# VectorE prepares the decode queries, the factors of c and the new keys at gate unit 2 instead of gate unit 5

## The chip, the cores and the metric

The kernel runs on all 8 cores of one Trainium2 chip. Each core runs the same program on its own tokens: 64 of the 512 prompt positions and one of the 8 decode sequences (4 new tokens, 2048 cached ones). No core waits for another. The metric is the device time of the slowest core, in microseconds (us).

## The reference, cut to what matters

One layer of a hybrid decoder, all in float32. For the change only the projections and the attention matter:

```
z = rms_norm(x) @ w_in          # u, q, k, v, f_logit, gate_ssm, gate_att
q, k = rms_norm per head(q), rms_norm per head(k)
c = cumsum(log_sigmoid(f_logit + b_f))
prompt:  p = softmax(q k^T * scale + c_q - c_k, causal);   y = p v
decode:  s_past = q k_past^T * scale + r_past + c_new
         s_new  = q k_new^T  * scale + c_new_q - c_new_k
         y = softmax([s_past, s_new]) [v_past; v]
merged = sigmoid(gate_ssm) * (y_ssm @ w_br_ssm) + sigmoid(gate_att) * (y_att @ w_br_att)
```

Behind it follow the output projection and a SwiGLU feed-forward network.

## The kernel before, in words

**Units.** The weights are cut into units of 128x1024 values (512 KB). SyncE's queue loads them in one fixed order into a ring of slots; a slot is loaded again when TensorE has used the unit that lay in it. Every float32 product is made of three: ScalarE rounds a unit to its high part (`hi_to`, line 493), VectorE computes the rest, raw minus high (`lo_to`, line 508), and TensorE multiplies high weights by the high and the low part of the activations (lines 518 and 519) and low weights by the high part (line 522). Here "hi(n)" and "lo(n)" are these two steps for unit n. In the stretch that concerns us there are four slots for high parts, so hi(n) waits until unit n-4 has been used.

**Stages.** First come 48 units: 32 of the window (u, k, v of all tokens, line 532) and 16 of q between them. Then follow the 88 units of `REST_ORDER`, which begins with 27 gate units, numbered 0 to 26 here (eight make one 68x512 piece of the gates). Between the gate units the rest of the attention is done. After these 88 come the units of the GLU, of both branch projections, of the output and of the feed-forward network.

**VectorE's order by hand.** VectorE executes a list that is written out by hand. For gate unit k it does first what is placed at step k, and last `lo_to(...)`, which makes lo(k+4). So the place of a piece of work in this list decides which lo parts it stands ahead of:

- step 0: lo(4)
- step 1: the norm of the eighth key head (`norm_key(HEADS - 1)`: line 1916, a reciprocal, and line 1917), then lo(5)
- steps 2, 3, 4: lo(6), lo(7), lo(8)
- step 5: the preparation (lines 2064 to 2087), then lo(9)
- step 6: the copy of c's factors `c_row` (line 2090), then lo(10)
- step 7: the softmax of the first head pair begins (lines 2099 to 2102), then lo(11)
- step 9: the division of the first pair (lines 2108 and 2109)

**The preparation.** `k_new` gets the keys of the four new tokens (line 2068); `qz` is cleared and gets the decode queries of both groups of heads (lines 2072, 2074); `cum_s` and `cum_p` get c of the own tokens spread over selector matrices (lines 2077, 2082). Its end is announced by the semaphore `s_selp` (line 2087). It waits itself for `s_used` at `U_REST` (all 48 first units used), `s_xo`, `s_kn` at 8 (all key heads normed), `s_qt` (queries turned), and for the selector tables that GpSimd's queue loads (`s_sels`, `s_stage`).

**Who uses it.** TensorE waits for `s_selp` in `spread_c` (lines 1468 and 1470), which stands behind gate unit 6 (`CQ_STEP`) and ahead of unit 7. Behind unit 7 stand the scores of the first head pair (`prompt_scores`, lines 1450 and 1452), behind unit 11 the transposes of its probabilities (line 1460). `qz` and `k_new` are read by the decode scores (lines 1550, 1560) only some 160 us later. ScalarE waits for `s_selp` too, ahead of the first value input, at unit 27.

**Beside it.** In the same stretch GpSimd scales the sums of the state-space branch (lines 892 to 897) and then runs its scan, and ScalarE copies those sums (`copy_bu`, line 1032).

Of the kernel before, what the change touches and what calls it, by code (L numbers as in the profile page):

```python
# [159 lines left out]
B_STEP, C_AT, C_SIGN_AT = 24, 8, 24  # L160
BU_STEP = 27
Z_COL = 300
CQ_STEP = 6
NEAR_STEP = 19
K_OUT_AT = 20
PAIR_STEP, PAIR_EACH, PAIR_TURN = 7, 4, 4
# [54 lines left out]
def build(nc, a):  # L221
# [480 lines left out]
    with nc.Block() as block:  # L702
# [562 lines left out]
        def _(pe):  # L1265
# [70 lines left out]
            def sum_keys(h):  # L1336

                pe.wait_ge(s_ksq, h + 1)
                if h:
                    pe.wait_ge(s_kr, h)  # L1340
                else:
                    pe.wait_ge(s_un, KH)
                for half in range(2):
                    mm = pe.matmul(ps[:, 6 + half, 0:HT], ones[:, :], stage[:, h % 2, half * HT:(half + 1) * HT],
                                   start=True, stop=True)
                mm.then_inc(s_ks, 1)
# [116 lines left out]
            def spread_c():  # L1463

                pe.wait_ge(s_selp, 1)
                pe.wait_ge(s_buc, KH)
                for pr in range(HEADS // 2):
                    pe.matmul(ps[:, 5, 2 * pr:2 * pr + 2], cum_p[:, pr, :, :].rearrange("p e n -> p (e n)"),
                              ones[0:HEADS, 0:2], start=True, stop=True)
                pe.matmul(ps[:, 5, HEADS:HEADS + 2], cum_s[:, :], ones[0:HEADS, 0:2], start=True, stop=True)\  # L1470
                  .then_inc(s_cq, 1)
# [104 lines left out]
            for i, (kind, k) in enumerate(REST_ORDER):  # L1576
                n = U_REST + i
                if kind == "gate":
# [7 lines left out]
                    if k == 1:  # L1586
                        sum_keys(HEADS - 1)
                    if k == CQ_STEP:
                        spread_c()
# [186 lines left out]
        def _(eng):  # L1776
# [4 lines left out]
            def exp_exact(out, x, whole, bits):  # L1781
# [24 lines left out]
            are, aim, dt, ang, r, r_cos, mag, t1, t2, k, den = (  # L1806
                disc[:, n, :] for n in (0, 1, 2, 3, 4, 5, 8, 9, 10, 11, 12))
# [105 lines left out]
            def norm_key(h):  # L1913

                eng.wait_ge(s_kr, h + 1)
                dve(eng, eng.reciprocal(k_root[:, :], k_root[:, :]))
                eng.scalar_tensor_tensor(k_t[:, h, :], k_t[:, h, :], vecs[:, V_KG:V_KG + 1], k_root[:, :], ALU.mult,
                                         ALU.mult).then_inc(s_kn, 1)
# [100 lines left out]
            for i, (kind, k) in enumerate(REST_ORDER):  # L2019
# [41 lines left out]
                    continue  # L2061
                if k == 1:
                    norm_key(HEADS - 1)
                if k == CQ_STEP - 1:
                    eng.wait_ge(s_used, U_REST)
                    eng.wait_ge(s_xo, 2)
                    eng.wait_ge(s_kn, HEADS)
                    dve.also(eng.tensor_copy(k_new[:, :, :], k_t[:, :, SEQ:T]))
                if k == CQ_STEP - 1:

                    eng.wait_ge(s_qt, 2)
                    dve(eng, eng.memset(qz[:, :, :], 0.0))
                    for g in range(2):
                        dve.also(eng.tensor_copy(qz[:, 4 * g:4 * g + 4, 4 * g:4 * g + 4],
                                                 q_t[:, 4 * g:4 * g + 4, OWN_P:OWN]))
                    eng.wait_ge(s_sels, 16)
                    dve.also(eng.tensor_tensor(
                        cum_s[:, :].rearrange("p (r t) -> p r t", t=DEC_SEQ),
                        sel_s[:, :].rearrange("p (r t) -> p r t", t=DEC_SEQ),
                        cum[:, SEQ:T].unsqueeze(1).broadcast_to([HEADS, ROWS // DEC_SEQ, DEC_SEQ]), ALU.mult))  # L2080
                    eng.wait_ge(s_stage, 32)
                    dve.also(eng.tensor_tensor(
                        cum_p[:, :, :, :].rearrange("p r e n -> p (r e) n"),
                        sel_p[:, :, :, :].rearrange("p r e n -> p (r e) n"),
                        cum[:, PAST:SEQ].unsqueeze(1).broadcast_to([HEADS, HEADS, OWN_P]), ALU.mult))
                    dve.settle(eng)
                    eng.sem_inc(s_selp, 1)
                if k == CQ_STEP:
                    eng.wait_ge(s_cq, 1)
# [272 lines left out]
```

## Time and profile before

| | us |
|---|---|
| median of 3 runs (lowest, highest) | 1082.48 (1080.78, 1131.24) |
| the profiled execution | 1082.78 |
| its span, slowest core (core 3) | 1080.6 |
| spans of the eight cores | 1068.8 to 1080.6 |
| busy on core 3: TensorE, VectorE, ScalarE, GpSimd | 1015.0, 796.2, 622.7, 313.7 |

The profiled execution is 2.2 us longer than its span. Times in the rows below count from the first instruction of the core they are read from. A timeline row gives the start, the busy time, the engine, the line, the operation and the tiles, and in brackets how long the engine had been idle and what ended that.

### The profile page before, as it was taken

The numbers are of one execution on the slowest core, as the hardware profiler recorded it, in microseconds if no ns is written. First come the engines' busy times: TensorE is split into PE (matmuls) and PEld (weight loads), VectorE is DVE, ScalarE is ACT, GpSimd is POOL, SyncE is SP. The second block draws the span as 40 slices with busy tenths as digits, with TensorE's granted clock in tenths as the row PEclk, the third lists the DMA queues.
The fourth block names the chain that finished last, engine by engine and source line by source line (L and its number), as shares of the span: only waits on it lengthen the run. The fifth ranks groups of instructions, "written<-read, shape, count | busy, mean of one in ns | idle before, by whom it ended". The sixth has DMA issues, their size and how long they took to land.

```text
span 1080.6 us, 15624 instructions; the slowest of 8 cores (1068.8 to 1080.6 us)
## 1 busy us (share of the span) xinstructions
PE 1015.0 (94%) x5978; PEld 680.0 (63%) x5978; DVE 796.2 (74%) x1005; ACT 622.7 (58%) x776; POOL 313.7 (29%) x507
## 2 busy tenths in 40 slices
PE   5989999999889999989987999999999999999998
PEld 4769999999634778766644565554444544444453
DVE  5986666785679756646654998888887878877786
ACT  5633333442547544534753767876666767666665
POOL 2592344217599888833240000000000000000000
PEclk9999999999979999999998999999999999999999
DMA  8555223012486976798999999999999999999997
GB/s 270 186 180 190 79 62 116 21 40 89 144 261 190 304 242 214 229 299 272 325 329 265 312 328 338 326 340 326 333 337 328 341 329 330 332 331 335 324 339 237
DMA packets 79769, 274.79 MB, mean 254 GB/s; under 512 B 10172, under 2 KB 10340, under 8 KB 78988
## 3 DMA queue, kind: packets, MB, share of 16 engines
q1 hardware_dynamic: 74384, 255.59, 72.5%
q0 software_dynamic: 5168, 17.94, 5.2%
q8 instruction: 47, 0.77, 0.3%
q14 instruction: 26, 0.21, 0.1%
q10 hardware_dynamic: 144, 0.28, 0.1%
HBM read 272.59 MB, written 1.18 MB: 253 GB/s over the span
## 4 chain that ended last, share of the span: by engine, by line
PE 49%; DMA 26%; DVE 17%; ACT 5%; issue 3%; SPq 0%; ACTq 0%; DVEq 0%
PE ps L532 15%; DMA w_raw<-w_up 13%; DVE w_lo L508 10%; DMA w_raw<-w_down 9%; PE ps L522 7%; PE ps L518 6%; PE ps L519 6%; ACT w_hi L493 3%; DMA page<-cache_v,idx 2%; PE ps L1500 1%; PE ps L1501 1%; PE ps L1505 1%; PE ps L1318 1%; PE ps L1530 1%; PE ps L1523 1%
## 5 line engine op out<-in xcount | busy, mean ns | idle before, releaser
L508 DVE TENSOR_TENSOR w_lo<-w_raw,w_hi 128x1024 fp32r<-128x1024 f32 x464 | 573.7, 1252 | 183.0 <-ACT w_hi L493 177.4
L493 ACT ACTIVATE w_hi<-w_raw 128x1024 fp32r<-128x1024 f32 x464 | 486.4, 1058 | 290.8 <-PE ps L532 77.9
L518 PE MATMUL ps<-w_hi,x_hi 128*68 128x512 f32 x352 | 140.3, 398 | 1.6 <-ACT w_hi L493 1.4
L519 PE MATMUL ps<-w_hi,x_lo 128*68 128x512 f32 x352 | 138.5, 394 | 0.0
L522 PE MATMUL ps<-w_lo,x_hi 128*68 128x512 f32 x352 | 114.8, 407 | 5.9 <-DVE w_lo L508 1.5
L532 PE MATMUL ps<-xn_hi,w_hi 128*128 128x258 f32 x512 | 108.9, 295 | 11.1 <-ACT xn_hi L957 11.1
L532 PE MATMUL ps<-xn_lo,w_hi 128*128 128x258 f32 x512 | 105.6, 288 | 0.5 <-DVE xn_lo L1839 0.5
L532 PEld LDWEIGHTS ps<-xn_hi,w_hi 128*128 128x128 f32 x512 | 82.0, 194 | 14.2 <-issue 12.1
L532 PEld LDWEIGHTS ps<-xn_lo,w_hi 128*128 128x128 f32 x512 | 81.2, 194 | 1.3 <-DVE xn_lo L1839 1.3
L522 PEld LDWEIGHTS ps<-w_lo,x_hi 128*68 128x68 f32 x352 | 40.6, 138 | 62.7 <-DVE w_lo L508 49.9
L518 PEld LDWEIGHTS ps<-w_hi,x_hi 128*68 128x68 f32 x352 | 48.5, 138 | 45.4 <-ACT w_hi L493 15.1
L518 PE MATMUL ps<-w_hi,h_hi 128*68 128x512 f32 x176 | 69.9, 397 | 2.2 <-ACT w_hi L493 1.8
L519 PE MATMUL ps<-w_hi,h_lo 128*68 128x512 f32 x176 | 69.2, 393 | 0.0
L532 PE MATMUL ps<-xn_hi,w_lo 128*128 128x258 f32 x512 | 67.4, 284 | 0.0
L519 PEld LDWEIGHTS ps<-w_hi,x_lo 128*68 128x68 f32 x352 | 48.6, 138 | 26.9
L532 PEld LDWEIGHTS ps<-xn_hi,w_lo 128*128 128x128 f32 x512 | 64.2, 190 | 0.8 <-issue 0.8
L522 PE MATMUL ps<-w_lo,h_hi 128*68 128x512 f32 x176 | 58.0, 411 | 2.6 <-DVE w_lo L508 0.2
L518 PE MATMUL ps<-w_hi,value_in 128*68 128x512 f32 x128 | 54.1, 423 | 2.2 <-ACT gates_b L1144 2.2
L519 PE MATMUL ps<-w_hi,value_in 128*68 128x512 f32 x128 | 51.7, 404 | 0.0
L873 POOL TENSOR_TENSOR h_prod<-hs,coef 128x128 f32<-128x128 f32 x66 | 47.5, 720 | 5.1
L875 POOL TENSOR_TENSOR h_t<-h_prod 128x64 f32<-128x64 f32 x68 | 41.1, 604 | 5.3
L522 PE MATMUL ps<-w_lo,value_in 128*68 128x512 f32 x128 | 41.3, 405 | 0.6 <-DVE w_lo L508 0.6
(400 smaller groups left out, 1494.2 us busy)
## 6 DMA issues: line engine op xcount, KB each, us to landing
w_raw<-w_up SPq DMA_DIRECT2D x176, 512.0 KB, 13.9
w_raw<-w_down SPq DMA_DIRECT2D x88, 512.0 KB, 14.2
w_raw<-w_gate SPq DMA_DIRECT2D x64, 512.0 KB, 5.6
w_raw<-w_kvu SPq DMA_DIRECT2D x48, 512.0 KB, 5.7
w_raw<-w_out SPq DMA_DIRECT2D x32, 512.0 KB, 8.2
w_raw<-w_q SPq DMA_DIRECT2D x16, 512.0 KB, 5.9
w_raw<-w_br_ssm SPq DMA_DIRECT2D x16, 512.0 KB, 12.7
w_raw<-w_br_att SPq DMA_DIRECT2D x16, 512.0 KB, 11.3
```

The source lines that it names most:

```text
L493: act.activation(w_hi[hi_slot[n]][:, :], w_raw[s][:, :], ACT.Copy).then_inc(s_hi, 1)
L508: eng.tensor_tensor(w_lo[s][:, :], w_raw[s][:, :], w_hi[hi_slot[n]][:, :].bitcast(F32), ALU.subtract)\
L518: pe.matmul(out, hi(KU * j + kt), whi[:, cols], start=j == 0 and kt == 0, stop=False)
L519: pe.matmul(out, lo(KU * j + kt), whi[:, cols], start=False, stop=False)
L522: mm = pe.matmul(out, hi(KU * j + kt), wlo[:, kt * NT:(kt + 1) * NT], start=False, stop=j == units - 1 and kt == KU - 1)
L532: mm = pe.matmul(ps[:, bank + half, 0:HT], w[:, kt * P:(kt + 1) * P], x[:, s * KW + kt, half * HT:(half + 1) * HT], start=first, stop=last ...
L873: step(pool, pool.tensor_tensor(h_prod[:, :, :, :], x.unsqueeze(1).broadcast_to([P, 2, 2, STILES]), coef[:, :, :, :], ALU.mult))
L875: step(pool, pool.tensor_tensor(h_t[:, :, :], h_prod[:, :, 0, :], h_prod[:, :, 1, :], ALU.add))
L1318: mm = pe.matmul(ps[:, 5, m * 16 * BLOCKS:(m + 1) * 16 * BLOCKS], pw_nat[:, w % 2, s, g, :, :].rearrange("p c n -> p (c n)"), u_nat[:, w / ...
L1500: pe.matmul(ps[:, kt, :], piece(whi, kt, b), pt_hi[:, b, :], start=b == 0, stop=False)
L1501: pe.matmul(ps[:, kt, :], piece(whi, kt, b), pt_lo[:, b, :], start=False, stop=False)
L1505: mm = pe.matmul(ps[:, kt, :], piece(wlo, kt, b), pt_hi[:, b, :], start=False, stop=b == SEQ // P - 1)
```

## The change

Both halves of the preparation stand at step `PREP_STEP` = 2 instead of `CQ_STEP - 1` = 5. `spread_c` and the copy of `c_row` stay at step 6. No instruction is added or removed, no wait is changed.

```diff
-CQ_STEP = 6
+PREP_STEP, CQ_STEP = 2, 6
@@ in VectorE's list @@
-                if k == CQ_STEP - 1:
+                if k == PREP_STEP:
                     eng.wait_ge(s_used, U_REST)
                     eng.wait_ge(s_xo, 2)
                     eng.wait_ge(s_kn, HEADS)
                     dve.also(eng.tensor_copy(k_new[:, :, :], k_t[:, :, SEQ:T]))
-                if k == CQ_STEP - 1:
+                if k == PREP_STEP:
 
                     eng.wait_ge(s_qt, 2)
                     dve(eng, eng.memset(qz[:, :, :], 0.0))
```

## Rows read from the trace of the kernel before

**Rows 1.** The page, chain that ended last: shares of the span by engine.

```profile
PE 49%; DMA 26%; DVE 17%; ACT 5%; issue 3%; SPq 0%; ACTq 0%; DVEq 0%
```

**Rows 2.** Spans and mean granted clock of three cores.

```profile
core 0: 1072.7 us, clock 0.989
...
core 3: 1080.6 us, clock 0.984
...
core 5: 1077.1 us, clock 0.980
```

**Rows 3.** Chain of waits of core 3, in order of time: start, us, what.

```profile
301.64 0.65 DVE k_new L2068
...
303.26 1.07 DVE cum_p L2082
304.43 1.86 PE ps L1468 x8
```

**Rows 4.** Timeline of core 3, VectorE, 295 to 319 us.

```profile
295.23 6.40 DVE L508 TENSOR_TENSOR w_lo<-w_raw,w_hi 128x1024 fp32r<-128x1024 f32 x4
...
304.97 1.54 DVE L508 TENSOR_TENSOR w_lo<-w_raw,w_hi 128x1024 fp32r<-128x1024 f32 x1 [0.64 <-ACT w_hi L493]
...
306.84 1.25 DVE L508 TENSOR_TENSOR w_lo<-w_raw,w_hi 128x1024 fp32r<-128x1024 f32 x1
313.50 0.75 DVE L2099 SCALAR_TENSOR_TENSOR prob<-ps,c_row,mask_p 128x512 f32<-128x512 f32 x1 [5.42 <-PE ps L1452]
...
318.66 0.75 DVE L2109 SCALAR_TENSOR_TENSOR prob<-prob,stat,rstd 128x512 f32<-128x512 f32 x1
```

**Rows 5.** Timeline of core 3, TensorE, 298 to 323 us.

```profile
298.53 0.68 PE L522 MATMUL ps<-w_lo,value_in 128*68 128x512 f32 x2
304.43 1.86 PE L1468 MATMUL ps<-ones,cum_p 8*128 8x2 f32 x8 [5.22 <-DVEq L2087]
...
306.65 0.70 PE L518 MATMUL ps<-w_hi,value_in 128*68 128x512 f32 x1
...
309.41 1.98 PE L1450 MATMUL ps<-k_t,q_t 128*64 128x512 f32 x4
...
313.32 0.70 PE L518 MATMUL ps<-w_hi,value_in 128*68 128x512 f32 x1
...
318.79 0.39 PE L518 MATMUL ps<-w_hi,value_in 128*68 128x512 f32 x1
...
320.17 0.60 PE L1460 MATMUL ps<-ident,prob 128*128 128x128 f32 x4
320.69 1.08 PE L1450 MATMUL ps<-k_t,q_t 128*64 128x512 f32 x4
...
322.75 0.45 PE L518 MATMUL ps<-w_hi,value_in 128*68 128x512 f32 x1
```

**Rows 6.** Timeline of core 3, ScalarE: the high part of unit 9.

```profile
303.88 1.06 ACT L493 ACTIVATE w_hi<-w_raw 128x1024 fp32r<-128x1024 f32 x1 [5.26 <-DMA w_raw<-w_gate]
```

**Rows 7.** Stretches of core 3: busy time by engine, granted clock, DMA share, GB/s.

```profile
304.40:309.40 5.00, 4.97 (x16) 3.42 (x16) 2.86 (x3) 2.87 (x3) 4.92 (x5) 0.50 1.01 366
...
316.10:320.00 3.90, 3.90 (x19) 2.32 (x18) 3.29 (x5) 3.14 (x3) 3.59 (x5) 1.00 0.73 148
```

**Rows 8.** Timeline of core 0, TensorE: its three silences in this stretch.

```profile
279.43 1.18 PE L1332 MATMUL ps<-uz,b_t 128*128 128x272 f32 x4 [1.80 <-ACT bu_sb L1032]
291.98 1.12 PE L522 MATMUL ps<-w_lo,value_in 128*68 128x512 f32 x2 [2.17 <-DVE w_lo L508]
299.46 1.86 PE L1468 MATMUL ps<-ones,cum_p 8*128 8x2 f32 x8 [3.87 <-DVEq L2087]
```

**Rows 9.** Stretches of core 0, columns as in rows 7.

```profile
292.00:295.50 3.50, 3.50 (x8) 1.66 (x8) 3.50 (x3) 2.25 (x3) 3.50 (x3) 0.52 1.01 411
```

**Rows 10.** Timeline of core 5, TensorE: the same wait for `s_selp`.

```profile
305.75 1.86 PE L1468 MATMUL ps<-ones,cum_p 8*128 8x2 f32 x8 [5.22 <-DVEq L2087]
```

**Rows 11.** The last 380 us of core 3, columns as in rows 7.

```profile
700.00:1080.00 380.00, 365.49 (x1479) 184.22 (x1477) 302.26 (x263) 259.40 (x257) 0.00 (x0) 1.00 0.98 327
```

## The prediction

> **What bounds the kernel now.** I read the page first, its chain that ended last: TensorE and the transfers have most of the span, VectorE 17% of it [rows 1]. So the kernel changes hands between engines, and what a place in VectorE's list is worth must be read in its own stretch. The change lives between 295 and 314 us of core 3, the slowest core [rows 2]. There the chain of waits is plain: VectorE's preparation runs from 301.64 us (`k_new`) until TensorE starts `spread_c` at 304.43 us [rows 3]. That is 2.79 us of VectorE time on the chain, and TensorE had been silent for 5.22 us when it ended [rows 5].
>
> The timeline of VectorE says why it was late. Ahead of the preparation stand four lo parts in a row, lo(5) to lo(8), 6.40 us together from 295.23 us, 1.6 us each [rows 4]. TensorE needs only lo(5) and lo(6) before `spread_c`: it multiplied with lo(6) at 298.53 us for 0.68 us, and then had nothing until 304.43 us [rows 5]. So 3.2 us of lo(7) and lo(8) and 2.8 us of preparation stood in one line, and the first of the two was for units that TensorE could not yet start, because `spread_c` stands ahead of unit 7 in its order.
>
> **The change, part by part.** The preparation moves ahead of lo(6). What was 5+6+7+8+preparation becomes 5+preparation+6+7+8.
>
> 1. The preparation begins when lo(5) is done, at 295.23 + 1.6 = 296.8 us. All that it waits for is old by then: the 48 first units, the queries and the selector tables, and the eighth key head, which VectorE itself norms just before (step 1). I cost it at the same 2.79 us; it lies under GpSimd's work in the old place and in the new one.
> 2. It pushes lo(6), lo(7) and lo(8) back by 2.79 us each. lo(6) is needed at once: TensorE's 298.53 us becomes 301.32 us. This is a new wait of 2.8 us, and it is the price of the change. Queued behind the preparation on VectorE are just these three; who waits for them is TensorE alone. ScalarE's high parts wait for used units, and unit 6 is used 2.8 us later, but the high part that needs this, hi(10), comes behind hi(9), which waits for its transfer until 303.88 us [rows 6].
> 3. The old wait of 5.22 us is gone: `s_selp` comes at 299.6 us, before TensorE is done with unit 6 at 301.32 + 0.68 = 302.0 us. `spread_c` starts at 302.0 instead of 304.43 us: 2.43 us earlier. This is the same sum as removing lo(7) and lo(8) from the line (3.2 us) and adding what TensorE does with lo(6) behind it (0.7 us).
> 4. What is late next? `spread_c` takes 306.65 - 304.43 = 2.22 us [rows 5], so unit 7 can start at 304.2 us. lo(7) is ready at 302.8 us, lo(8) at 304.4 us and unit 8 is far off. lo(9) hangs on the transfer of unit 9: hi(9) ends at 303.88 + 1.06 = 304.94 us and lo(9) at 306.5 us, as before [rows 4, 6]; unit 9 cannot be reached before unit 7 (2.76 us), the scores (3.91 us) and unit 8. So no transfer takes the 2.43 us back here. The softmax of the first pair waited 5.42 us for TensorE's scores [rows 4], so it moves with them.
> 5. The transfers: the loads are freed by used units. The one that unit 6 frees is issued 2.8 us later, those from unit 7 on 2.4 us earlier. The queue has a backlog: in the stretch from 304.4 to 309.4 us the DMA engines are busy all the time at 366 GB/s [rows 7]. I cost this at nothing; without that backlog unit 16 would come 2.8 us later, for a unit that TensorE reaches more than 20 us on.
>
> **The clock.** This is the one term that the trace leaves open. After the silence TensorE ran at a granted clock of 0.50, the lower level of 1.2 GHz, and was back at 1.00 from 316.1 us on [rows 7]. At the low level unit 7 took 2.76 us and the scores 3.91 us (306.65 to 309.41 to 313.32 us); at the full one a unit takes 1.38 us (318.79 to 320.17 us) and the scores 2.06 us (320.69 to 322.75 us) [rows 5]. If the new silence, 2.8 us instead of 5.2, lowers the clock for as long as the old one did, the gain stays at 2.43 us. If it does not lower it at all, `spread_c` (1.1 us by halving), unit 7, scores and unit 8 save up to 1.1 + 1.4 + 1.9 + 1.4 = 5.8 us more. But VectorE then becomes the limit: lo(10) ends at 306.84 + 1.25 = 308.1 us as before, and only behind it comes the first pair, which takes 318.66 + 0.75 - 313.50 = 5.9 us until its division is done [rows 4]. The transposes could start at 314.0 instead of 320.17 us [rows 5], and with the units before them TensorE still gets some 5.5 us in all. So the bounds are 2.4 and 5.5 us. Core 0 tells where to stand: a silence of 1.80 us was followed by a matmul group at full speed, but after one of only 2.17 us (at 291.98 us) [rows 8] the clock was 0.52 for the next 3.5 us [rows 9]. The new silence is longer than that, so I stand near the low end: 2.43 plus a tenth of the way, 2.8 us.
>
> The Trainium skill, TensorE: Matmul & The Clock Gate (Part 1: The HAM clock gate), says that the throttled clock is the default and that activity releases it, so that silence is what costs. By that rule a kernel with a shorter silence is nearer to the full clock, and its sum would be the 5.5 us; core 0's row shows that a silence of 2.17 us can already be too long, so the measurement decides for the lower sum.
>
> **Is it kept to the end?** From 700 us on the DMA engines are busy 98% of the time at 327 GB/s [rows 11]. A stage that the transfers bound keeps an earlier start only if its loads start earlier too. They do, because each load waits for a used unit and the ring is 10 to 12 units deep. The cores show it: core 0 starts `spread_c` at 299.46 us, 4.97 us ahead of core 3, and ends 7.9 us ahead [rows 2, 5, 8]. Against it stands core 5: 1.3 us behind core 3 at that point [rows 10], yet it ends 3.5 us ahead [rows 2]. Cores differ later by more than what this change moves.
>
> All cores have the same order and much the same wait (3.87 us on core 0, 5.22 us on cores 3 and 5) [rows 5, 8, 10], so the slowest one gains as well. The sum: 1082.78 us for the profiled execution (span 1080.6 us and 2.2 us around it) less 2.8 us is 1080.0 us. The median of the runs, 1082.48 us, lies 0.3 us below that execution, so both give 1080 us.
>
> **The rivals.**
>
> - Forecast, chance 0.55: the shift of 2.43 us is kept and the clock behaves much as before. 1080.0 us, its own range 1078.3 to 1081.3 us.
> - The clock stays up on the slow cores, chance 0.15: 5.5 us, 1077.3 us. For it speaks that the silence is nearly halved, against it core 0's 2.17 us. This is the way in which the rule of the page named above would have it.
> - The gain is lost later, chance 0.20: 1082.6 us. For it speaks the transfer-bound last third, and core 5 against core 3; against it cores 0 and 3.
> - Slower, chance 0.06: the new silence ahead of lo(6) lowers the clock, and it comes back later, counted from `spread_c`, than the 11.7 us of before (304.43 to 316.1 us) [rows 5, 7]. Each further unit at the low clock costs 2.76 - 1.38 = 1.38 us. Two more of them eat the 2.43 us; with three the kernel is 1.7 us slower, 1084.5 us.
> - The change does not do what it says, chance 0.04: one of the things that the preparation waits for is late at the new place and VectorE stands still there, with lo(6) behind it. Each us of that is one more of TensorE's wait; from 2.4 us on nothing is gained. About 1083 us.
>
> **How the numbers follow.** Predicted is the likeliest case, 1080.0 us. From 1077.0 us (the full clock) to 1083.0 us (nothing gained) the range holds the first three cases but for their edges, some 0.85; the runs shown lie between 1080.78 and 1082.78 us apart from one far off, which these bounds allow for. Faster or slower by over 2% (about what a measurement of this kernel can tell from no change) would be 21.6 us. The largest gain that I can work out is 5.5 us. Nothing in this stretch reaches that bound, so: faster 0.01, the same 0.97, slower 0.02.
>
> **What would show it.** Step 1: VectorE's `k_new` copy directly behind one lo part after the eighth key's norm, and the preparation over 2.8 us later. Step 2: TensorE's matmuls with lo(6) wait 2.8 us or a bit more for VectorE. Step 3: line 1468 no longer waits for line 2087 and starts 2.4 us earlier, counted from the end of the last window unit. Step 4: hi(9) still waits for its transfer, and unit 9 does not. Clock: its stretch of 0.50 begins and ends earlier, or is missing. Carry: the same lead at the first decode scores (line 1550) and at the end. The prediction is wrong if `spread_c` starts as early as worked out and the span does not follow, if a second silence shows between `spread_c` and unit 9, or if the clock stays low past unit 9.

## The result, and the profile after

| | before | after |
|---|---|---|
| median of 18 runs (lowest, highest), us | 1082.57 (1080.78, 1134.86) | 1079.35 (1076.23, 1137.52) |
| ratio after to before, 95% interval | | 0.9966 [0.9953, 0.9979] |
| profiled execution, us | 1082.78 | 1077.16 |
| its span, slowest core (core 3 both times), us | 1080.6 | 1075.2 |

The change gains 0.34%. That is 3.2 us by the medians and 3.7 us by the ratio (0.0034 x 1082.6), with an interval from 2.3 to 5.1 us. The two profiled executions differ by 5.6 us, more than the effect; so they serve to find places, and the medians give the size. In the few executions like the slowest of the table four of the cores ran at a mean granted clock of 0.81 to 0.84, where it is 0.98 to 0.99 otherwise, and the ratio is made without them.

Spans and clocks of the three cores shown before, after the change:

```profile
core 0: 1064.5 us, clock 0.989
...
core 3: 1075.2 us, clock 0.986
...
core 5: 1067.4 us, clock 0.989
```

The timeline of VectorE on core 3, after, answers to [rows 3, 4]:

```profile
294.05 1.66 DVE L508 TENSOR_TENSOR w_lo<-w_raw,w_hi 128x1024 fp32r<-128x1024 f32 x1
295.64 0.61 DVE L2068 COPY k_new<-k_t 128x32 f32<-128x32 f32 x1
...
297.49 0.67 DVE L2082 TENSOR_TENSOR cum_p<-sel_p,cum 8x512 f32<-8x512 f32 x1
298.31 4.84 DVE L508 TENSOR_TENSOR w_lo<-w_raw,w_hi 128x1024 fp32r<-128x1024 f32 x3
303.87 1.46 DVE L508 TENSOR_TENSOR w_lo<-w_raw,w_hi 128x1024 fp32r<-128x1024 f32 x1 [0.72 <-ACT w_hi L493]
...
307.02 0.75 DVE L2099 SCALAR_TENSOR_TENSOR prob<-ps,c_row,mask_p 128x512 f32<-128x512 f32 x1
...
312.46 0.75 DVE L2109 SCALAR_TENSOR_TENSOR prob<-prob,stat,rstd 128x512 f32<-128x512 f32 x1
```

The preparation stands directly behind lo(5) and takes 298.31 - 295.64 = 2.67 us, without a wait inside. Three lo parts follow it. The softmax of the first pair waited 5.42 us for TensorE before [rows 4]; its first instruction (line 2099) now waits for nothing: VectorE has become the later of the two.

The timeline of TensorE on core 3, after, answers to [rows 5]:

```profile
299.92 0.68 PE L522 MATMUL ps<-w_lo,value_in 128*68 128x512 f32 x2 [2.55 <-DVE w_lo L508]
300.53 1.13 PE L1468 MATMUL ps<-ones,cum_p 8*128 8x2 f32 x8
...
302.02 0.70 PE L518 MATMUL ps<-w_hi,value_in 128*68 128x512 f32 x1
...
304.78 1.08 PE L1450 MATMUL ps<-k_t,q_t 128*64 128x512 f32 x4
...
313.26 0.66 PE L1460 MATMUL ps<-ident,prob 128*128 128x128 f32 x4 [0.65 <-DVE prob L2109]
```

The wait of 5.22 us ahead of `spread_c` (line 1468) is gone, and one of 2.55 us ahead of the products with lo(6) has come. The last row is the second reading: TensorE arrives at the first transposes (line 1460) 0.65 us before VectorE has divided the probabilities. Before, those transposes started at 320.17 us without a wait [rows 5].

ScalarE on core 3, after, the high part of unit 9, for [rows 6]:

```profile
302.78 1.06 ACT L493 ACTIVATE w_hi<-w_raw 128x1024 fp32r<-128x1024 f32 x1 [5.22 <-DMA w_raw<-w_gate]
```

Stretches of core 3 and then of core 4, after, columns as in [rows 7]:

```profile
301.50:304.50 3.00, 3.00 (x9) 1.73 (x9) 2.28 (x3) 1.55 (x2) 3.00 (x4) 0.50 0.97 374
305.00:308.00 3.00, 3.00 (x11) 1.04 (x8) 2.85 (x5) 2.97 (x4) 2.92 (x3) 1.00 1.02 399
```

```profile
303.00:313.00 10.00, 10.00 (x21) 3.79 (x21) 6.81 (x8) 7.82 (x9) 9.36 (x14) 0.50 0.97 378
```

Both cores have the same silence of 2.55 us ahead of lo(6). On core 3 the lower level (1.2 GHz) lasts only until unit 7 is done, where it had lasted until 316 us before [rows 7]; on core 4 it goes on for over 10 us. Core 4 therefore starts its first transposes 41.2 us behind its last window unit, 1.7 us later than before (39.5 us); the other seven cores start them at 36.3 to 37.1 us, before at 39.0 to 44.5 us. But core 4 is not the same case in both executions. In both executions half of the cores are held up early on by ScalarE's copy (line 1032), for which line 1332 waits 3.4 to 4.6 us instead of some 2 us, and these are not the same cores both times. Core 4 waited 2.11 us there before and 3.79 us after. The four cores that waited 3.44 to 4.58 us there before (1, 3, 5 and 7) started their transposes at 41.9 to 44.5 us, so 41.2 us is not late for such a core.

The chain that ended last, by engine, after, for [rows 1]:

```profile
PE 37%; DMA 28%; POOL 14%; DVE 13%; issue 4%; ACT 3%; SPq 1%; ACTq 0%; DVEq 0%; POOLq 0%
```

GpSimd had no share before [rows 1]; now it has 14%. The chain of core 3 in order of time says where it enters:

```profile
451.72 0.36 POOL hs L876
452.08 0.39 issue
452.48 8.65 DMA page<-cache_k,idx
461.13 0.04 issue
461.17 1.08 PE ps L1550 x16
```

GpSimd fetches the first pages of the key cache four steps ahead of the end of its scan. The page lands 8.65 us later, and only then can the first products with a key page (line 1550) start. The rows of the waits in that stretch show it on three cores, here core 3 (total, times, longest):

```profile
PEld ps L1550 <- DMA page<-cache_k,idx: 2.1, 1, 2.1
```

On core 1 it is 1.6 us and on core 6 1.9 us; before, no core has such a row. This row is of the weight loads (PEld). The multiplications stood still for less, because the two products ahead of them (line 1545, which opens the decode scores and needs no page) were still running:

```profile
458.60 2.04 PE L1545 MATMUL ps<-decay,sel_row 128*128 128x512 f32 x2 [1.27 <-DVE decay L2033]
461.17 1.08 PE L1550 MATMUL ps<-page,qz 128*32 128x128 f32 x16 [0.53 <-DMA page<-cache_k,idx]
```

So TensorE's own wait for the page is 0.53 us on core 3, 0.04 us on core 1 and 1.03 us on core 6. On cores 1 and 3 the clock was at 0.50 here, and line 1545 took about twice the time that it took before.

**Where the gain is, stage by stage.** Each number below is the start of the first instruction of a line, counted from the start of the last matmul of the window units (line 532) of the same core, mean over the 8 cores, in us, good to 0.1. "First decode scores" is line 1545, which stands ahead of the wait for the page. "Sums of y" are the first products of the state-space branch's outputs (line 1570), which need GpSimd's finished scan.

```
                   spread_c  first       first key    first decode  sums
                   starts    transposes  page fetched scores        of y
before              26.4      41.1        172.9        185.9         215.4
after               23.7      37.2        175.6        182.2         212.1
e1_prep3            23.5      37.8        175.0        182.8         213.3
e2_prep4            24.9      39.0        174.5        184.1         213.2
e3_split5           25.6      40.8        172.8        185.7         215.7
e4_split3           22.3      36.4        175.3        182.3         213.2
e5_fill_before      26.9      37.7        175.3        182.6         213.5
e6_fill_after       24.4      36.4        175.2        182.6         214.2
e7_gather_early     24.0      37.5        155.3        182.5         212.0
e8_split3_gather    22.2      36.2        155.8        182.4         213.1
e9_double_before    29.5      45.0        170.9        189.8         219.4
e10_double_after    28.0      41.6        175.3        186.6         216.2
e11_gather_before   26.3      41.5        155.4        186.3         215.9
```

The change has 2.7 us at `spread_c` and 3.9 us at the transposes, so 1.2 us come in between, where TensorE has the same work and the clock differs. Of that 3.7 us are left at the decode scores, and 3.3 us at the sums of y. TensorE comes 3.7 us earlier to the decode scores while the first key page is fetched 2.7 us later: that is the page wait. At line 1550, behind the wait, the mean lead is 3.1 us (186.9 before, 183.8 after).

Behind that point the eight cores of one execution differ from each other by more than the change moves (the stage from the sums of y to the scores with the new keys takes about 30.4 us on some cores and about 35 us on others, in every kernel). So the size at the end is read from the timed ratio alone.

### The profile page after: what moved, and what is told of

It reads as the page before. It is cut to its first block, busy times and chain, and to the rows that moved or that the text cites. A ratio compares the mean times of both kernels' runs of the same rounds, so it can differ in the third digit from the quotient of the medians.

```text
span 1075.2 us, 15624 instructions; the slowest of 8 cores (1064.5 to 1075.2 us)
## 1 busy us (share of the span) xinstructions
PE 1012.6 (94%) x5978; PEld 682.9 (64%) x5978; DVE 797.0 (74%) x1005; ACT 621.5 (58%) x776; POOL 318.7 (30%) x507
## 4 chain that ended last, share of the span: by engine, by line
PE 37%; DMA 28%; POOL 14%; DVE 13%; issue 4%; ACT 3%; SPq 1%; ACTq 0%; DVEq 0%; POOLq 0%
PE ps L532 15%; DMA w_raw<-w_up 12%; DMA w_raw<-w_down 11%; DVE w_lo L508 8%; PE ps L522 6%; POOL h_prod L873 5%; PE ps L518 4%; PE ps L519 4%; POOL hs L876 4%; POOL h_t L875 3%; DMA page<-cache_v,idx 3%; ACT w_hi L493 3%; PE ps L1318 1%; DMA x_raw<-x_t 1%; DMA page<-cache_k,idx 1%
## 5 line engine op out<-in xcount | busy, mean ns | idle before, releaser
L873 POOL TENSOR_TENSOR h_prod<-hs,coef 128x128 f32<-128x128 f32 x66 | 50.4, 764 | 5.1
L876 POOL TENSOR_TENSOR hs<-h_t,hs 128x64 f32<-128x64 f32 x68 | 43.7, 643 | 5.3
## 6 DMA issues: line engine op xcount, KB each, us to landing
w_raw<-w_up SPq DMA_DIRECT2D x176, 512.0 KB, 13.7
```

The source lines that it names most:

```text
L873: step(pool, pool.tensor_tensor(h_prod[:, :, :, :], x.unsqueeze(1).broadcast_to([P, 2, 2, STILES]), coef[:, :, :, :], ALU.mult))
L876: step(pool, pool.tensor_tensor(hs[:, :, :, t], h_t[:, :, :], hs[:, :, :, t], ALU.add))
```

## The experiments

The two theories at the start. **Line:** the time follows from what stands in VectorE's line ahead of what TensorE needs, and each us there is one us of the end. **Clock:** the silence itself counts, by the lower clock behind it. The rival to both: the gain is capped by the next bound, first VectorE's softmax of the first pair, then GpSimd's pages. All ratios are to the kernel before on the same chip. Experiments 1 and 2, 3 and 4, and 5 ran on three chips, where the kernel before took 1083.92, 1091.42 and 1092.0 us. The change was timed once, for the result (0.9966), so an experiment and the change are compared through two ratios, each with its own interval.

**1. Other places for the same work.**

```diff
-PREP_STEP, CQ_STEP = 2, 6
+PREP_STEP, CQ_STEP = 3, 6
```

> The preparation stands at step 3, behind lo(6) and ahead of lo(7) and lo(8). Theory of the line (what counts is which lo parts stand ahead of the announcement that spread_c waits for): spread_c starts 3.2 us (two lo parts of 1.6 us) before the old place, 23.8 us behind the last window unit on core 3 instead of 27.0 us, some 0.6 us before the changed kernel (24.4 us), and lo(6) waits for nothing. Total 3 to 4 us below before, like the changed kernel or up to 1 us better. Rival of the clock (the gain of the changed kernel comes mostly from cutting the long silence in two, so that the low clock ends sooner): here the silence ahead of spread_c is one piece of 2.1 us; if the clock falls in it as it did on core 0 after 2.17 us, the low stretch is as long as before and the total is only 2.5 to 3.2 us below before.

Measured: 1079.18 against 1083.92 us, ratio 0.9962 [0.9946, 0.9977]. TensorE on core 3:

```profile
298.25 1.86 PE L1468 MATMUL ps<-ones,cum_p 8*128 8x2 f32 x8 [1.41 <-DVEq L2087]
```

There is no wait ahead of lo(6) now, and the one ahead of `spread_c` is back, at 0.71 to 2.61 us by core. Three cores wait for the first key page here too. Both places reach `spread_c` at nearly the same time (23.5 and 23.7 us in the table), as the sum of the line says, and the time is the same within the intervals. The rival of the clock is not tested by the total: its 2.5 to 3.2 us lie inside the interval (2.5 to 5.9 us) as well.

```diff
-PREP_STEP, CQ_STEP = 2, 6
+PREP_STEP, CQ_STEP = 4, 6
```

> The preparation stands at step 4, with only lo(8) put behind it. Theory of the line: spread_c starts 1.6 us before the old place (25.4 us behind the last window unit), total 1.6 us below before, half of what the change gives. Rival of the clock: the silence of 3.6 us stays one piece, the clock falls as before, and the total is 1.6 us below before or less; if the gain of the changed kernel is a matter of any earlier place, it would be 3 us.

Measured: 1078.56 against 1083.92 us, ratio 0.9960 [0.9941, 0.9979]. Here one lo part fewer is passed. The profile agrees with the line: `spread_c` is 1.5 us earlier than before instead of 2.7, behind a wait of 2.86 us on core 3 and up to 4.32 us on the others. The time does not show it: a gain of half the size was expected, and the interval (2.3 to 6.4 us of gain) does not reach down to that. At the sums of y this kernel is 2.2 us ahead of before, the change 3.3 us. No core waits for a page here, but that could return 1 us at most (below). Why step 4 is as good as step 2 in the timed runs stays open.

**2. Only what is needed early.** The copy of `k_new` and the queries `qz` are read 160 us later. These kernels move them to step 25 and leave the factors of c at step 5 or at step 3.

```diff
-                if k == PREP_STEP:
+                if k == LATE_STEP:       # 25: k_new, qz, then s_selp
...
+                if k == PREP_STEP:       # 5 or 3: cum_s, cum_p, then s_selp
@@ ScalarE, ahead of the first value input @@
-            act.wait_ge(s_selp, 1)
+            act.wait_ge(s_selp, 2)
```

> The preparation of before cut in two: c's factors (cum_s, cum_p, 1.3 us) stay at step 5, the new keys and decode queries (1.5 us) go to step 25, where TensorE needs them only 100 us later. Theory of the line: spread_c starts 1.5 us before the old place (25.5 us behind the last window unit), total 1.5 us below before, and nothing is lost at step 25. Rival (VectorE's work is merely moved and paid for at the new place): no gain, 0 to 0.5 us.

Measured: 1080.47 against 1083.92 us, ratio 0.9978 [0.9962, 0.9994], a gain of 2.4 us with 0.6 to 4.1 us around it. `spread_c` comes 0.8 us earlier, half of the 1.5 us expected. The interval holds what was expected, but the profile does not show where the gain is: at the transposes the lead is 0.3 us, at the decode scores 0.2 us, and at the sums of y the kernel is 0.3 us behind the one before.

> Only c's factors stand at step 3, behind lo(6); the new keys and decode queries stand at step 25. Theory of the line: spread_c starts 3.2 + 1.5 = 4.7 us before the old place, about 22.3 us behind the last window unit on core 3, and TensorE is silent for under 1 us ahead of it, so the clock has no reason to fall there on cores 1, 3, 5 and 7. Total 4.7 us below before, or up to 6 us with the clock kept. Rival (the next bound takes it: GpSimd's scan and the key pages that it fetches behind the scan, for which TensorE already waited 2.1 us on core 3 of the changed kernel): total no better than the changed kernel, 3.2 us below before, with the wait for the pages grown to 4 us or more.

Measured: 1081.41 against 1083.92 us, ratio 0.9990 [0.9962, 1.0018]. This was to be the best of the four, and it isn't separable from no gain at all. One of its 11 timed executions that make the ratio took 1094.73 us, with a granted clock of 0.959 on core 6; without it their mean is 0.9980 of that of the kernel before, a gain of 2.2 us, which is still less than expected. At `spread_c` the line theory held: 4.1 us earlier than before. But on core 3 TensorE then does this:

```profile
298.57 1.05 PE L1468 MATMUL ps<-ones,cum_p 8*128 8x2 f32 x8 [1.06 <-DVEq L2089]
...
313.23 0.66 PE L1460 MATMUL ps<-ident,prob 128*128 128x128 f32 x4 [2.49 <-DVE prob L2111]
```

The wait is now at the transposes: 2.5 to 2.7 us for VectorE's division on cores 1, 3 and 7, up to 1.7 us on four others. The stretch behind it, columns as in [rows 7], has a mean granted clock of 0.57:

```profile
313.00:320.00 7.00, 6.77 (x16) 2.51 (x17) 4.69 (x7) 1.97 (x3) 6.14 (x12) 0.57 0.96 208
```

In the table the lead over the change, 1.4 us at `spread_c`, is 0.8 us at the transposes and gone at the decode scores (182.3 and 182.2 us). So the gain went at a next bound, but mostly not at the one that the rival named. That was the page wait, grown to 4 us or more; it is at most 2.5 us for the weight loads and 1.5 us for the products (cores 0, 2 and 6). VectorE's division and the low clock behind it come first.

**3. The clock by itself.** Dummy matmuls fill the silence. Nothing else is moved; what they write is overwritten.

```diff
 def spread_c():
+    pe.wait_ge(s_kr, HEADS)
+    for _ in range(22):
+        pe.matmul(ps[0:OWN, 7, 0:7 * OWN], xo_hi[:, 0, :], xo_hi[:, 0:7, :]...,   # 476 columns
+                  start=True, stop=True, ...)
     pe.wait_ge(s_selp, 1)
```

> The kernel before, with 22 matmuls of 476 columns on operands at hand and an unused bank, put on TensorE ahead of its wait for the preparation; their results are not used. They fill the 5.2 us of silence, so the clock has no reason to fall, while VectorE's line stays as it was. Theory of the line alone: spread_c starts when it did and the total stays within 1 us of before (or a little above, if the filler overshoots). Theory that the clock carries a good part: units 7 and 8 and the scores run at the full clock, the first transposes come some 3 to 4 us earlier behind spread_c, and the total is 2 to 4 us below before, as much as the change gives.

Measured: 1089.65 against 1091.42 us, ratio 0.9980 [0.9961, 0.9999], a gain of 2.2 us. TensorE on core 3 of this kernel:

```profile
298.54 5.00 PE L1465 MATMUL ps<-value_in 128*68 128x476 f32 x22
303.95 1.05 PE L1475 MATMUL ps<-ones,cum_p 8*128 8x2 f32 x8 [0.41 <-DVEq L2094]
...
314.79 0.66 PE L1460 MATMUL ps<-ident,prob 128*128 128x128 f32 x4 [0.26 <-DVE prob L2116]
```

`spread_c` starts no earlier (26.9 us in the table, before 26.4), so the line is as long as it was. It takes 1.05 us instead of 1.86 [rows 5], the clock stays at 1.00 through the scores, and the transposes come 3.4 us earlier than before. So the silence had a price of its own. That it doesn't simply add to the line's is argued, not shown: with the full clock VectorE's division is the last to come (0.26 us here, up to 0.37 us on other cores), and on three cores the page wait opens (0.5 to 1.5 us for the products).

```diff
 def product(n, ...):
+    if n == U_REST + 6:
+        pe.wait_ge(s_kr, HEADS)
+        for _ in range(11):
+            pe.matmul(...)               # as above
     pe.wait_ge(s_lo, n + 1)
```

> The changed kernel, with 11 such matmuls inside unit 6, ahead of its wait for lo(6), where the new silence of 2.5 us lies; their results are not used. Theory that the clock carries a good part of the difference between cores: the low stretch behind spread_c is gone on cores 1, 3 and 6 of the changed kernel's pattern, the transposes of the first pair come 34 to 35 us behind the last window unit instead of 37.2 us on average, total 1 to 2 us below the changed kernel. Rival (VectorE's chain of the first pair, behind lo(10), is already what bounds the transposes): no gain over the changed kernel.

Measured: 1088.69 against 1091.42 us, ratio 0.9971 [0.9952, 0.9990]; the change has 0.9966. Filling what is left of the silence adds nothing. The first transposes on core 3:

```profile
317.11 1.11 PE L1465 MATMUL ps<-ident,prob 128*128 128x128 f32 x4 [3.22 <-DVE prob L2114]
```

The clock is now up behind `spread_c` on every core. On cores 1, 3, 5 and 6 VectorE's chain takes this back as a wait of 2.25 to 3.22 us, and on 1, 3 and 6 the clock is at 0.50 again for 6.8 to 10.2 us from about there. The other four start their transposes at 34.6 or 34.7 us, without that wait; on these, and on core 5, the products stand still for the first key page instead, for 1.2 to 1.75 us. So two bounds, VectorE's softmax and GpSimd's pages, stand behind the silence.

**4. Double the cost.** `k_new`'s copy and `cum_p`'s product are done three times, in the old place and in the new one.

```diff
+                    for _ in range(2):
+                        dve(eng, eng.tensor_copy(k_new[:, :, :], k_t[:, :, SEQ:T]))
+                        dve(eng, eng.tensor_tensor(cum_p...))
                     dve.settle(eng)
                     eng.sem_inc(s_selp, 1)
```

> The kernel before, with the copy of k_new and the product cum_p done three times instead of once ahead of the announcement at step 5: 2 x (0.7 + 1.1) = 3.6 us more on VectorE. If what VectorE does there is on the path that sets the end, the total is 3.6 us above before (and up to 5 us with the longer silence). Rival (a later stage takes such shifts back): under 1.5 us above before.

Measured: 1096.65 against 1091.42 us, ratio 1.0037 [1.0016, 1.0057], 4.0 us more (1.7 to 6.2). `spread_c` is 3.1 us later, after a wait of 8.15 us on core 0:

```profile
308.40 1.86 PE L1468 MATMUL ps<-ones,cum_p 8*128 8x2 f32 x8 [8.15 <-DVEq L2093]
```

> The same threefold work, at step 2 of the changed kernel. There it stands ahead of lo(6), for which TensorE waits. Theory: TensorE's wait for lo(6) grows from 2.5 to 6.1 us and the total is 3.6 us above the changed kernel, that is about where before is. Rival (the moved work is off the path now): TensorE waits longer for lo(6) but the total stays within 1 us of the changed kernel, because the first pair behind lo(10) sets the pace.

Measured: 1091.16 against 1091.42 us, ratio 1.0003 [0.9983, 1.0023], so 0.0037 x 1091.4 = 4.0 us more than the change by the two ratios. On core 3:

```profile
305.53 1.12 PE L522 MATMUL ps<-w_lo,value_in 128*68 128x512 f32 x2 [5.54 <-DVE w_lo L508]
306.59 1.86 PE L1468 MATMUL ps<-ones,cum_p 8*128 8x2 f32 x8
```

In both places a us more of preparation is about a us more of the kernel, as well as intervals of some 2 us to either side can tell, and it goes through the wait that the prediction named: ahead of `spread_c` in the old place, ahead of lo(6) in the new one. In the profiled executions the 3.1 us (29.5 - 26.4) and 4.3 us (28.0 - 23.7) at `spread_c` are 4.0 and 4.1 us at the sums of y.

**5. The pages behind GpSimd's scan.** The first four key pages are fetched eight scan steps earlier.

```diff
-            if t == OWN_P - 4:
+            if t == OWN_P - 12:
```

> The kernel before, with only the key pages fetched earlier. There no page was waited for on any core. Theory: no gain, within 0.5 us of before. Rival (an earlier fetch helps in itself, by moving transfers out of a crowded stretch): 1 us or more below before.

Measured, on the kernel before: 1092.57 us, ratio 0.9996 [0.9975, 1.0017]. Nothing, as expected where no core waits for a page.

> The changed kernel, with the first four key pages fetched 12 instead of 4 steps ahead of the end of GpSimd's scan, some 10 us earlier. In the changed kernel TensorE waited up to 2.1 us for the first page on cores 1, 3 and 6. Theory (the pages behind the scan are the next bound and take back part of the gain): that wait is gone on all cores, the stretch from the first decode scores to the sums of y shrinks from 29.9 to 29.0 us on average, total 0.5 to 1.5 us below the changed kernel. Rival (the wait is absorbed anyway by the stages behind it): the wait is gone but the total stays at the changed kernel's.

Measured, on the change: 1086.24 against 1092.0 us, ratio 0.9959 [0.9942, 0.9976]. The page waits are gone from all cores. Against the change's 0.9966 this is 0.8 us less, and the intervals overlap for the most part. From the decode scores to the sums of y it takes 29.5 us, the change 29.9 us. So the page wait that brought GpSimd 14% of the chain costs 0.4 us of the mean core there; the theory had 0.9 us.

> Only c's factors at step 3, the new keys and decode queries at step 25, and the key pages fetched earlier. Without the earlier fetch this order had its first decode scores 182.3 us behind the last window unit, as the changed kernel (182.2 us), but the sums of y 1.1 us later. Theory: with the pages in time the total falls to the changed kernel's or 1 us below it, 3.5 to 5 us below before. Rival (what it lost lies elsewhere, in TensorE's 2.5 us wait for the first pair's division and the low clock behind it): the total stays 1 to 2 us below before.

Measured, on `e4_split3`: 1086.48 us, ratio 0.9951 [0.9931, 0.9972]: 5.3 us less than before, the best point estimate of all. There is no page wait on any core, and the chain is again without GpSimd:

```profile
PE 49%; DMA 28%; DVE 14%; ACT 5%; issue 3%; SPq 1%; ACTq 0%; DVEq 0%
```

Against `e4_split3` alone it is 4.2 us by the ratios, though the intervals meet, and about 1.1 us of this is the one execution of 1094.73 us named above. But the profiled executions do not bear that out: both stand at 182.4 us at the decode scores (182.3 without the early fetch) and at 213.1 us (213.2) at the sums of y. The page wait is gone and another loss is there: without a page wait five cores of `e8_split3_gather` still take 31.2 or 31.3 us for this stage, and 29.7 to 29.8 us on the others. Core 3 is one of the five; two stretches of it:

```profile
458.60:468.00 9.40, 8.29 (x55) 5.85 (x54) 5.39 (x5) 3.55 (x4) 7.29 (x10) 0.82 0.65 239
480.00:490.00 10.00, 10.00 (x53) 6.31 (x54) 4.47 (x6) 2.22 (x4) 0.94 (x1) 0.83 0.74 258
```

Its clock is below 1.00 in both. Before the change no core takes more than 29.8 us for this stage, and core 3's clock is 1.00 throughout. So this version is the fastest of those run, but where its lead over `e4_split3` lies, and whether it is more than the width of two intervals, isn't shown.

## Why the prediction was right, and where it missed

**Forecast.** 1080.0 us was predicted; 1079.35 us was measured, and 1078.9 us by the ratio. The time is that of the first case, the shift of the line. The gain was 2.8 us by the sum and is 3.7 us by the ratio, and its interval (2.3 to 5.1 us) holds the 2.43 us of the line alone as well as 5 us, so the time by itself does not choose among the mechanisms; the profile and the experiments have to.

**Step 1, the preparation in the new place.** It held. Predicted 2.79 us from 296.8 us on; measured 2.67 us, directly behind lo(5). It waits for nothing inside, so the rival in which the change doesn't do what it says is out.

**Step 2, the new wait.** It held. Predicted 2.8 us ahead of the products with lo(6); measured 2.55 us on cores 3 and 4 and 1.61 us on core 0, where lo(5) had been waited for already (2.18 us).

**Step 3, the shift of `spread_c`.** It held: 2.43 us predicted, 2.7 us measured as the mean over the cores (26.4 - 23.7), 2.6 us on core 3 (27.0 - 24.4). `e1_prep3` and `e2_prep4` move `spread_c` about as the same sum says (2.9 and 1.5 us earlier, 3.2 and 1.6 us expected; `e3_split5` moves it 0.8 of 1.5 us), and `e9_double_before` and `e10_double_after` show that what stands in this line comes out at the end in about its full size.

**Step 4, what is late next.** It held as far as it went, and it stopped too early. hi(9) still waits 5.22 us for its transfer, which holds nobody up. The prediction named VectorE's first pair as the limit with a full clock; TensorE already meets it on core 3 by 0.65 us, where the low stretch is short, and `e4_split3` and `e6_fill_after` run into it by 2.5 and 3.2 us.

**Step 5, the transfers.** No unit is waited for by TensorE in this stretch of core 3 after the change. The step was not tested further.

**The clock.** This is the term that was mis-sized. I gave it 0.4 us (2.8 less 2.43; a tenth of the way to 5.5 us is 0.3 us). The milestones show 1.2 us as the mean over the cores (3.9 at the transposes less 2.7 at `spread_c`), because on cores 1, 3 and 6 the lower clock now ends with unit 7, while on core 4 it lasts for 13.7 us, as on core 3 before. The bound of 5.5 us was not worked out to the end (its own times, 320.17 less 314.0 us, give 6.2 us at the transposes), but it was of the right size: on core 3 the transposes are 5.6 us earlier (42.7 - 37.1). That core came out as in the rival with the full clock, though the clock did fall, for a short time. The Trainium skill, TensorE: Matmul & The Clock Gate (Part 1: The HAM clock gate), has silence as what costs and activity as what releases the clock; `e5_fill_before` agrees with that direction (0.9980 with nothing moved but the silence filled), and core 3 and core 4 show that the time at the lower clock behind the same 2.55 us isn't fixed by the silence alone. Nor did the row of core 0 on which I leaned settle it: a silence of 2.17 us was followed by a clock of 0.52 there, and on core 6 after the change one of the same 2.17 us, for the same lo(5), left it at 1.00.

**A second error of the other sign.** I costed GpSimd's part at nothing: it only lies beside the preparation, in both places. What I did not follow is that its list does not move forward with TensorE. The first key page came 2.7 us later behind the window and TensorE came 3.7 us earlier, so a page wait opened on three cores. The scan itself starts at nearly the same time (32.4 us before, 32.8 us after, mean over the cores); up to the first fetch it takes 142.8 instead of 140.5 us for the same instructions, while VectorE is busy beside it for 100.6 instead of 98.0 us. One of its instructions (line 873) took 0.52 us before where VectorE was idle beside it, and 0.99 us on average where it was busy. That VectorE's shorter idle times are what slows the scan fits these numbers; no run tests it. `e7_gather_early` takes the page wait away and is 0.8 us faster by the ratios, which is inside the noise; so the miss changes the picture of the chain more than the time.

**Carry.** It held: 3.7 us at line 1545 and 3.1 us at line 1550, the one that the prediction named, 3.3 us at the sums of y, 3.7 us by the timed ratio. The case in which the gain is lost later (1082.6 us) gave no sign of itself. The slower rival's sign came on one core of eight: on core 4 the clock comes back 14.4 us behind `spread_c` (11.7 us was the mark), and shortly past the end of unit 9 (315.5 against 314.6 us), which the prediction had named as a sign of being wrong. Whether that core lost by it is open. It is 1.0 us earlier at `spread_c` (24.6 against 25.6 us) and 1.7 us later at the transposes (41.2 against 39.5 us), but it had not been held up by ScalarE's copy before the change. Core 1 had been, and there the clock came back 14.7 us behind `spread_c` without the change. The mean over the cores, and the time, went the forecast's way.

## What to carry to other kernels

In an engine's list written out by hand, work that others need stands best, by the sum, directly ahead of the first item that they need later than it (the timed runs could not tell steps 2, 3 and 4 apart); the price of moving it is read from the new wait that opens, and the sum is shift minus that wait, here 5.2 us of wait against 2.6. Then go on along the path until the next engine that doesn't move with it is found, for that one decides what a second improvement is worth: two further steps that were to bring 1 to 2 us each (`e4_split3` and `e6_fill_after`) brought nothing that can be told from none here, with VectorE's softmax next on some cores and GpSimd's pages on others. An effect of 0.3% is seen only in many timed runs; a single profiled execution exaggerated it (5.6 us against 3.2 us).

## What the runs showed of the hardware

The same silence of 2.55 us was followed by a short stretch at the lower clock on one core and by one of over 10 us on another, with the same instructions. A silence of 2.17 us was followed by a clock of 0.52 on core 0 before and left it at 1.00 on core 6 after. GpSimd's instruction of line 873 took 0.52 us beside an idle VectorE and 0.99 us on average beside a busy one. And a chain of waits can change its owner wholesale for a small reason: GpSimd went from 0 to 14% of the chain of core 3 through one page wait of 2.1 us for the weight loads (0.53 us for the products), whose removal gave no gain that can be told from none.
